# Three norms by token: column sums, roots and inverses on few columns, factors spread by products with the identity

**Trace summary.** The page is one execution under the profiler, slowest core; times in us unless marked ns, Lnnn a source line. Parts: engine busy times, 40 slices in busy tenths (PEclk is TensorE's granted clock), DMA queues, the critical chain, the costliest instruction groups (busy, mean ns, idle before and its releaser), DMA issues.

```text
span 1039.6 us, 14331 instructions
## 1 busy us (share of the span) xinstructions
PE 905.5 (87%) x6040; PEld 659.7 (63%) x6040; DVE 459.2 (44%) x806; ACT 352.4 (34%) x560; POOL 6.1 (1%) x13
## 2 busy tenths in 40 slices
PE   6999999999888957858676766999999989999997
PEld 6969978955246411413222231488999989999886
DVE  6799858511010010100101010198666676888852
ACT  5453474311010000100000010349565645656542
POOL 0000000000000000000000000000100000000000
PEclk9999999999899987978888896999999999999999
DMA  9775533989999999999999999972524245664551
GB/s 323 260 267 190 215 122 131 413 335 416 420 409 427 407 431 421 425 427 426 428 419 430 423 429 424 402 283 82 180 91 157 94 149 163 195 207 167 167 197 41
DMA packets 78333, 301.27 MB, mean 290 GB/s; under 512 B 4035, under 2 KB 30788, under 8 KB 62658
## 3 DMA queue, kind: packets, MB, share of 16 engines
q1 hardware_dynamic: 76624, 298.83, 73.1%
q10 hardware_dynamic: 1314, 1.07, 0.4%
q0 software_dynamic: 336, 0.53, 0.3%
HBM read 298.84 MB, written 1.05 MB: 288 GB/s over the span
## 4 chain that ended last, share of the span: by engine, by line
PE 57%; DMA 28%; DVE 8%; ACT 3%; SPq 1%; issue 1%; DVEq 0%; PEldq 0%; ACTq 0%
PE bank L1404 11%; DMA ring<-in_w_gate_e_dram 9%; DMA ring<-in_w_down_e_dram 8%; DMA ring<-in_w_up_e_dram 8%; PE bank L1071 7%; PE bank L1422 6%; PE bank L1295 3%; PE bank L1310 3%; PE bank L774 3%; PE bank L1129 3%; PE bank L683 2%; PE bank L710 2%; DVE big L1961 2%; DMA qvpr<-in_w_down_e_dram 2%; PE bank L1101 2%; PE bank L947 2%
## 5 line engine op out<-in xcount | busy, mean ns | idle before, releaser
L1071 PE MATMUL bank<-ring,big 128*32 128x512 f32 x768 | 163.9, 717 | 77.8 <-DMA ring<-in_w_up_e_dram 40.3
L1071 PEld LDWEIGHTS bank<-ring,big 128*32 128x32 f32 x768 | 38.9, 128 | 195.0 <-issue 91.1
L352 DVE TENSOR_TENSOR ring_parts<-ring,ring_parts 128x2048 fp32r<-128x2048 f32 (+1 forms) x54 | 118.8, 2248 | 37.1 <-ACT ring_parts L344 36.9
L344 ACT ACTIVATE ring_parts<-ring 128x2048 fp32r<-128x2048 f32 (+1 forms) x54 | 98.5, 1874 | 53.3 <-DMA ring<-in_w_up_dram 26.7
L1404 PE MATMUL bank<-mrg_parts,ring_parts 128*128 128x256 f32 x640 | 82.3, 281 | 0.0
L2248 DVE TENSOR_TENSOR xT<-bank,xT 128x512 f32<-128x512 f32 x32 | 22.1, 692 | 134.5 <-PE bank L1115 134.5
L1404 PEld LDWEIGHTS bank<-mrg_parts,ring_parts 128*128 128x128 f32 x640 | 78.5, 189 | 0.0
L2205 DVE TENSOR_TENSOR big<-big,const 128x128 f32<-128x128 f32 x14 | 3.5, 289 | 153.7 <-PE bank L1058 153.7
L1071 PE MATMUL bank<-hs,big 128*32 128x512 f32 x128 | 67.9, 683 | 0.0
L1101 PE MATMUL bank<-ring,big 128*32 128x512 f32 x336 | 46.0, 676 | 17.6 <-DMA ring<-in_w_down_e_dram 14.8
L1071 PE MATMUL bank<-qvpr,big 128*32 128x512 f32 x112 | 60.8, 695 | 0.6 <-DMA qvpr<-in_w_gate_e_dram 0.6
(11 more groups left out here) (417 smaller groups left out, 1623.4 us busy)
## 6 DMA issues: line engine op xcount, KB each, us to landing
ring<-in_w_up_e_dram SPq DMA_DIRECT2D x24, 2048.0 KB, 28.8
ring<-in_w_gate_e_dram SPq DMA_DIRECT2D x24, 2048.0 KB, 22.0
ring<-in_w_down_e_dram SPq DMA_DIRECT2D x17, 2048.0 KB, 21.1
ring<-in_w_in_dram SPq DMA_DIRECT2D x12, 2048.0 KB, 14.2
ring<-in_w_up_dram SPq DMA_DIRECT2D x22, 1024.0 KB, 7.3
ring<-in_w_down_e_dram SPq DMA_DIRECT2D x12, 1024.0 KB, 20.1
ring<-in_w_down_dram SPq DMA_DIRECT2D x5, 2048.0 KB, 8.2
ring<-in_w_out_dram SPq DMA_DIRECT2D x4, 2048.0 KB, 9.5
```

The lines of the kernel that those rows point to most:

```text
L344: signal(act.activation(pairs[stage][u % 3][0][:, part], raws[stage][u % 3][:, part], ACT.Copy), stage + "_hi")
L352: signal(eng.tensor_tensor(lo[:, part], raws[stage][u % 3][:, part], hi[:, part].bitcast(F32), ALU.subtract), name)
L1071: mm = pe.matmul(bank[part][CAP * j:CAP * j + CAP, :], xeT[:, c, CAP * j:CAP * j + CAP], w[j][c], start=(c == 0), stop=(c == DC - 1))
```

**Starting point.**

| | before |
|---|---|
| time, median of 3 runs | 1042.3 us (1041.31 to 1043.13) |
| span of the profiled execution, first to last instruction | 1039.6 us |
| busy: TensorE (PE) / VectorE (DVE) / ScalarE (ACT) | 905.5 / 459.2 / 352.4 us |
| mean granted clock of TensorE | 0.942 of full speed |
| HBM traffic | 288 GB/s over the span |
| chain that ended last, by engine | PE 57%, DMA 28%, DVE 8%, ACT 3% |

**Computes.**

```python
def rms_norm(x, g):
    y = xf * lax.rsqrt(jnp.mean(xf * xf, axis=-1, keepdims=True) + EPS)
    return (y * g.astype(jnp.float32)).astype(x.dtype)
...
        y = layer_norm(y, ln_g, ln_b)          # conformer_conv: 512 channels of a token
        return jax.nn.silu(y)
...
        q = rms_norm(q, q_norm_g[l])           # 256 tokens x 4 heads x 2 x 64
        k = rms_norm(k, k_norm_g[l])
...
        a = (p[:, :, 0] - lam * p[:, :, 1]).astype(v.dtype)
        o = rms_norm(o, subln_g) * (1.0 - lam_init)   # 256 tokens x 4 heads x 128
...
        merged = (gates[:, :, 0] * jnp.matmul(conv_out, w_conv_out[l])
                  + gates[:, :, 1] * jnp.matmul(attn_out, w_attn_out[l]))
        x = x + jnp.matmul(merged, w_out[l])
```

**Patch.** The keys' sums are taken as the queries' are: products with the squares as stationary operand leave 32 columns for queries and keys together, with the token on the partition. ScalarE takes one root of 32 columns and VectorE inverts these. A new function `spread` brings the factors back to the layout of the data: for each column of factors one product has this column, broadcast to 128 (or 64) stationary columns, as stationary operand and the 128x128 identity as moving operand, so that each partition of the bank gets the tokens' factors along the free axis. VectorE multiplies the data by the bank. The heads' norm (8 columns) and the convolution's (2 columns) go the same way. In TensorE's program the keys' spreading stands behind the first gate unit; the heads' sums behind the fifth product of the convolution's output, their spreading behind the sixth; the convolution's spreading between the last two gates. On VectorE the inverse of queries and keys moves ahead of the second gate unit's remainders. On ScalarE a load of the root's table and the heads' root move ahead of the squares of the memory. Waits on the semaphores that counted these steps become waits on the banks.

```diff
         turn[b] += 1
         place[u] = (b, turn[b])
 
+    sums = {("on", 0): ("osum", 0), ("var", 0): ("vsum", 0)}
     for i, u in enumerate(uses):
+        if u in sums:
+            put(sums[u], i % 8)
         if u is not None:
             put(u, i % 8)
     last = [(len(uses) + i) % 8 for i in range(8)]
...
         rs2 = [tiles["rs0"], tiles["rs1"]]
         st = sb("st", 128)
         w_f = sb("w_f", DC * 4)
-        q_norm = sb("q_norm", 49)
-        q_root, q_scale, q_neg, qk_gain = q_norm[:, 0:16], q_norm[:, 16:32], q_norm[:, 32:48], q_norm[:, 48:49]
+        q_norm = sb("q_norm", 65)
+        qk_root, q_root, k_root = q_norm[:, 0:32], q_norm[:, 0:16], q_norm[:, 16:32]
+        q_scale, q_neg, qk_gain = q_norm[:, 32:48], q_norm[:, 48:64], q_norm[:, 64:65]
         warm = sb("warm", 1)
         count_i = sb("count_i", 1, I32)
         bank = [ctx.enter_context(nc.psum_tensor(f"bank{i}", [P, 512], F32)) for i in range(8)]
...
             SQUARES[n] = squares_before
             squares_before += len(groups)
 
+        INVERSE = {"kn": 1, "var": 2, "on": 3}
         ROOTS = [(("n1", 0), T, D)] + [((k, i), 512, 64) for k in ("qn", "kn") for i in range(2)]
         ROOTS += [(("var", 0), T, 512), (("nmem", 0), T, D)] + [(("on", i), 512, P) for i in range(2)]
         ROOTS += [((k, 0), T, D) for k in ("n2", "nmix", "nffn")]
...
         memtok = att[:, 2048:4096].rearrange("p (t d) -> p t d", t=TT)
         mem_sq, mem_r, n2_r = st[:, 76:78], st[:, 78:80], st[:, 80:82]
         n1_sq, n1_r = st[:, 82:84], st[:, 84:86]
+        on_r, var_r = st[:, 86:94], st[:, 94:96]
         keys_w = spare[1].rearrange("p (k n) -> p k n", k=8)
         late_w = big[:, 1536:3584].rearrange("p (k n) -> p k n", k=8)
         g_row = const[:, CAT["dil_mask"][0]:CAT["gain_space"][1]]
...
                     linear(("gt", m), w, m % 4, hT)
 
             b = begin(pe, ("qn", 0))
-            pe.wait_ge(S["squares"], SQUARES["qn"] + 2)
-            for t in range(TT):
-                for h in range(4):
-                    mm = pe.matmul(b[:, 8 * t + 2 * h:8 * t + 2 * h + 2], sq[:, T * h + P * t:][:, 0:P], C("halves"),
-                                   start=True, stop=True)
+            for i, name in enumerate(("qn", "kn")):
+                pe.wait_ge(S["squares"], SQUARES[name] + 2)
+                for t in range(TT):
+                    for h in range(4):
+                        at = 16 * i + 8 * t + 2 * h
+                        mm = pe.matmul(b[:, at:at + 2], sq[:, 1024 * i + T * h + P * t:][:, 0:P], C("halves"),
+                                       start=True, stop=True)
             filled(mm, ("qn", 0))
-            for i in range(2):
-                b = begin(pe, ("kn", i))
-                pe.wait_ge(S["squares"], SQUARES["kn"] + i + 1)
-                filled(pe.matmul(b[:, :], C("blk64"), sq[:, 1024 + 512 * i:][:, 0:512], start=True, stop=True), ("kn", i))
+
+            def spread(use, factors):
+
+                b = begin(pe, use)
+                for at, r in factors:
+                    n = P // r.shape[1]
+                    for c in range(r.shape[1]):
+                        mm = pe.matmul(b[n * c:n * c + n, at:at + P], r[:, c:c + 1].broadcast_to([P, n]), ident,
+                                       start=True, stop=True)
+                filled(mm, use)
+
+            def key_factors():
+
+                pe.wait_ge(S["token_inv"], INVERSE["kn"])
+                for i in range(2):
+                    spread(("kn", i), [(T * h + P * t, k_root[:, 8 * t + 4 * i + 2 * h:][:, 0:2]) for h in range(2) for t in range(TT)])
 
             def block1_scores(h):
-                pe.wait_ge(S["qk_ready"], 2)
+                for i in range(2):
+                    copied(pe, ("kn", i))
                 for c in range(2):
                     scores(("s1", 2 * h + c),
                            [(a, b - a, qko[64 * c:64 * c + 64, h * T + t * P:h * T + t * P + P],
...
                             for t, (a, b) in enumerate(KEPT)])
 
             split_gates(0)
+            key_factors()
             split_gates(1)
             block1_scores(0)
             block1_scores(1)
...
                 mm = pe.matmul(b[:, 0:T], ones, big[:, (16 + c) * T:(17 + c) * T], start=(c == 0), stop=(c == 3))
             filled(mm, ("mu", 0))
             gates(13, 1)
-            norm_sum(("var", 0), sq[:, 1024:2048], 4)
-            gates(14, 2)
+            b = begin(pe, ("vsum", 0))
+            pe.wait_ge(S["squares"], SQUARES["var"] + 2)
+            for t in range(TT):
+                for c in range(4):
+                    mm = pe.matmul(b[:, t:t + 1], sq[:, 1024 + c * T + P * t:][:, 0:P], ones[:, 0:1], start=(c == 0), stop=(c == 3))
+            filled(mm, ("vsum", 0))
+            gates(14, 1)
+            pe.wait_ge(S["token_inv"], INVERSE["var"])
+            spread(("var", 0), [(P * t, var_r[:, t:t + 1]) for t in range(TT)])
+            gates(15, 1)
             freed.append(used[5])
             block1_scores(2)
             block1_scores(3)
...
                 scores(("o1", h), [(P * kt, T - P * kt, vtok[:, 512 * kt + P * h:][:, 0:P],
                                     sq[:, 512 * h + T * kt:][:, 0:T - P * kt], kt == 0, kt == 1) for kt in range(2)])
             linear(("co", 4), w_conv, 4, big[:, 16 * T:20 * T], 4)
+            b = begin(pe, ("osum", 0))
+            pe.wait_ge(S["squares"], SQUARES["on"] + 2)
+            for h in range(4):
+                for t in range(TT):
+                    mm = pe.matmul(b[:, 2 * h + t:2 * h + t + 1], sq[:, T * h + P * t:][:, 0:P], ones[:, 0:1], start=True, stop=True)
+            filled(mm, ("osum", 0))
+            linear(("co", 5), w_conv, 5, big[:, 16 * T:20 * T], 4)
+            pe.wait_ge(S["token_inv"], INVERSE["on"])
             for i in range(2):
-                b = begin(pe, ("on", i))
-                pe.wait_ge(S["squares"], SQUARES["on"] + i + 1)
-                filled(pe.matmul(b[:, :], ones, sq[:, 512 * i:512 * i + 512], start=True, stop=True), ("on", i))
-            for m in range(5, 8):
+                spread(("on", i), [(T * h + P * t, on_r[:, 4 * i + 2 * h + t:][:, 0:1]) for h in range(2) for t in range(TT)])
+            for m in range(6, 8):
                 linear(("co", m), w_conv, m, big[:, 16 * T:20 * T], 4)
             pe.wait_ge(S["mem_root"], 6)
             for i in range(4):
...
 
             w = u1024(pre_unit(pe, 1))
             for half in range(2):
-                pe.wait_ge(S["attn_out"], half + 1)
+                copied(pe, ("on", half))
                 for m in range(4):
                     b = begin(pe, ("ao", m)) if half == 0 else bank[PLACE[("ao", m)][0]]
                     for kk in (2 * half, 2 * half + 1):
...
 
                 w, n = {u: (w, n) for u, w, n in ROOTS}[use]
                 i = [u for u, _, _ in ROOTS].index(use)
-                read = {("var", 0): ("qk_ready", 1), ("on", 0): ("conv_z", 4), ("on", 1): ("qk_ready", 2),
-                        ("nmix", 0): ("attn_out", 2), ("nffn", 0): ("normed", 16)}
+                read = {("nffn", 0): ("normed", 16)}
                 if use in read:
                     act.wait_ge(S[read[use][0]], read[use][1])
                 b = arrive(act, use)
...
             for t in range(TT):
                 move(("v", t), vtok[:, 512 * t:512 * t + 512], 512)
             b = arrive(act, ("qn", 0))
-            emptied(act.activation(q_root, b[:, 0:16], ACT.Sqrt, bias=EPS, scale=1.0 / 64), ("qn", 0))
-            for i in range(2):
-                root(("kn", i))
+            emptied(act.activation(qk_root, b[:, 0:32], ACT.Sqrt, bias=EPS, scale=1.0 / 64), ("qn", 0))
             round_gates(2)
             gates(0, 4)
             gates(4, 4)
...
             square(big[:, 16 * T:20 * T], sq[:, 1024:2048], 1024)
             gates(13, 1)
             load_sqrt()
-            root(("var", 0))
+            b = arrive(act, ("vsum", 0))
+            emptied(act.activation(var_r, b[:, 0:2], ACT.Sqrt, bias=EPS, scale=1.0 / 512), ("vsum", 0))
             gates(14, 1)
             act.wait_ge(S["conv_z"], 4)
             signal(act.activation(sq[:, 1024:2048], big[:, 16 * T:20 * T], ACT.Sigmoid), "conv_sig")
...
             for h in range(4):
                 copied(act, ("o1", h))
             square(qko[:, 2048:3072], sq[:, 0:1024], 1024)
+            load_sqrt()
+            b = arrive(act, ("osum", 0))
+            emptied(act.activation(on_r, b[:, 0:8], ACT.Sqrt, bias=EPS, scale=1.0 / P), ("osum", 0))
             act.wait_ge(S["mem_in"], 16)
             for t in range(TT):
                 signal(act.activation(qko[:, D * t:D * t + D], memtok[:, t], ACT.Square, accum_out=mem_sq[:, t:t + 1]), "mem_root")
             act.wait_ge(S["mem_root"], 2)
             signal(act.activation(mem_r, mem_sq, ACT.Sqrt, bias=EPS, scale=1.0 / D), "mem_root")
-            root(("on", 0))
-            root(("on", 1))
             act.wait_ge(S["mem_root"], 4)
```

(37 more changed lines are left out.)

**After the run.** The kernel now needs 0.98% more time.

The changed kernel takes 1052.21 us (median of 4 runs, 1050.81 to 1055.28) against 1042.72 us for the kernel before (4 runs, 1041.31 to 1043.90): ratio 1.0098, 95% interval 1.0081 to 1.0115. The change makes the kernel 9.5 us slower. The profiled execution itself took 1052.21 us, its span is 1050.4 us, 10.8 us more than before. VectorE is busy 445.3 us instead of 459.2, TensorE 913.1 instead of 905.5: the work went down where the change meant it to, and the time went up.

The account below looks back on a forecast made before the run. VectorE was taken to set the pace in this stretch. Remainders 7.6 us late, convolution spreading plus 0.5 and heads plus 0.6 gave 1042.3 + 8.7 less a little slack, 1050.5 us, range 1046 to 1053.

Parts of the forecast that it names:

- the whole shift of the channel means: Second convolution: TensorE starts the channel means at 117.97 when the last tap ends; both move by VectorE's 7.6 us.
- Taking the two inverses away: Keys' norm on VectorE: two 512-column inverses of 3.35 us each go away, about 6.7 us.
- The factors are there only near 93 us: Behind first gate unit, ending near 89.3: spreading ends 93.0, last multiply 93.7, third unit's remainders 7.6 us after 86.11.
- VectorE has nothing else to do meanwhile: Before the keys' multiplies: in-order VectorE has no other work while waiting; remainders start 7.6 us late.
- The convolution's spread products cost 0.5 us, the heads' plus 0.6: TensorE: convolution's two spread products between gates, plus 0.5 us; heads gain 1.2, eight spread products cost 1.8, plus 0.6.
- The shift reaches the end, less a little slack: After the heads: chain through TensorE and expert weights' slots carries the shift to the end, 1042.3 + 8.7 less slack.
- The strongest way to the other side: Keys' factors ready in time: 6.7 us of inverses gained less some 4 us extra products, 1039 us; faster: chance 0.07.

**Why the prediction was right, and where its sizes were off.**

The forecast was 1050.5 us (1046 to 1053); the kernel took 1052.21 us, 9.5 us more than the 1042.72 us before. The main cause is the one forecast: the keys' factors come out of TensorE only behind the 96 products of the first gate unit, and VectorE, which works in order, stands still for them (9.82 us in the profile) with remainders and taps behind it that need nothing of the keys. When VectorE alone was given the remainders and eight taps ahead of the keys' multiplies (and the score maxima nine taps later), with TensorE's program unchanged, the kernel took 1046.56 us, at a ratio of 1.0048 (1.0033 to 1.0063) instead of 1.0098 (1.0081 to 1.0115). So the wait makes some 5 to 6 us (5.7 by the medians, 5.2 by the ratios), and TensorE's added work and its clock the rest.

That rest was not in the forecast. It took VectorE's lateness for the whole shift of the channel means and read TensorE as starting them at 117.97 us, the instant the last tap was done. But the first four of their eight products had started at 116.75 us, and TensorE had waited only 0.20 us for that tap. In the changed kernel these four start at 121.93 us, 5.2 us later by TensorE's own program, and the wait for the taps (3.51 us) adds 3.3 us. With the keys' norm alone changed, in an execution whose clock did not fall ahead of the means, the two parts are 2.0 and 3.3 us. At this joint, then, VectorE's order can give back 3.3 us; where the rest of the 5 to 6 us came from is not shown. One candidate is the clock behind the wait: with the keys' norm alone it fell at the means, and their last four products and the 16 behind them took 1.75 + 4.52 us instead of 1.13 + 3.45.

Point by point:

- *Taking the two inverses away saves 6.7 us of VectorE.* Right as busy time: two inverses of 3.35 us each became one of 0.35 us, and VectorE's busy time fell by 13.9 us in all. None of it reached the end. A shorter instruction gains nothing when the same engine then waits longer for its input.
- *The factors are there only near 93 us, and the third unit's remainders begin 7.6 us late, at 93.7.* In the profile they began at 94.61, 8.5 us late. The sum was near, two of its terms were not. The spread products were priced at 3.7 us, like the sums with two columns, and took 1.92: the price of one kind of narrow product was carried over to another. Each of these products shows as two records; a record of the spread products took 0.06 us, one of the sums 0.11. And the first gate unit was taken at the 11.7 us that it had before; in this execution it took 14.19, with the granted clock at 0.50 from 78 to 82 us. The two errors, minus 1.8 and plus 2.5 us, nearly cancelled, and that was luck. With the keys' norm alone changed, in the execution without this fall, the remainders began at 91.39, 5.3 us late.
- *VectorE has nothing else to do meanwhile.* Right of the program, not of the data: the roundings that the remainders need were done at 81.64 us, 13 us before VectorE took them up. The page "TensorE: Matmul & The Clock Gate" of the Trainium skill (section "Architectural detail: the array is 16× 32×32, not 1× 128×128") says that VectorE's queue is strictly first in, first out; the trace agrees, with 9.82 us of idle time in front of work that was ready.
- *The convolution's spread products cost 0.5 us, the heads' plus 0.6.* The convolution's took 0.44 us on the chain. The heads came out even: the shift was 9.0 us at the scores before them (140.19 against 131.19) and still 9.0 us behind them (173.56 against 164.61). With only these two norms changed the kernel took 1043.80 us, ratio 1.0009 (0.9997 to 1.0021).
- *The shift reaches the end, less a little slack.* It reaches the end: it was 8.5 us at the means and 10.8 us in the span. It runs through TensorE into the release of the slots in which the experts' weights land. The slack, for which half a microsecond was taken off without a row, does not show: the shift grew.
- *The strongest way to the other side, 1039 us (1039.6 by its terms), if the key factors were ready in time.* That way was not open. Even with the spread products moved ahead of the gate unit, so that the keys' multiplies found their factors at 82.85 us, the kernel took 1048.57 us, ratio 1.0049 (1.0033 to 1.0065). With 0.20 us of slack at the means TensorE's added products came through to the end, and the score maxima then waited 4.97 us, because both gate units stood ahead of the scores.

How much the clock adds stays open. The granted clock here stood at 0.50 or 1.00 in whole stretches of 2 us. The page "TensorE: Matmul & The Clock Gate" of the Trainium skill says in its section "What's actually happening" that TensorE's clock has two states, 1.2 and 2.4 GHz; the trace agrees. With the queries' sums moved between the value products, which breaks the run of 32 narrow records, the gate unit was back at 11.47 us in the profile and the kernel took 1049.93 us, but its ratio of 1.0061 (1.0041 to 1.0081) touches the interval of the changed kernel.

**What to carry to other kernels.**

An engine with spare time on average can still be the one that waits: before work is moved from VectorE to TensorE, look at where the result comes out in TensorE's order, and at what stands behind its first reader in the reader's order. If the producer can't come earlier, put independent work of the reader in front of the read; here that gave back 5 to 6 of 9.5 us with no instruction saved. Look at both engines where they meet: with 0.20 us of slack there, the products added on TensorE made it 2.0 us later even at the full clock, and this part stays when the reader no longer waits.

**What was not expected of the hardware.**

Narrow products can be followed by a fall of TensorE's clock although TensorE has hardly been idle. Behind 32 records with two columns each (3.5 to 4.0 us) the granted clock fell to 0.50 in the changed kernel, in the kernel before with the same sums added, and in the one with the spread products moved ahead. It stayed at 1.00 in the two other profiled kernels with the very same run, the one with the keys' part alone and the one with VectorE's order changed. Behind 16 such records it stayed at 1.00 in all three kernels that had them there. That the narrow products are the cause is not shown. In the kernel with the keys' part alone and in the one with the sums apart the clock fell after all, at the means, in front of which TensorE had stood idle (3.50 us in the former): 0.50 from 124 to 126 us in the former, 0.57 on the mean of 124 to 128 us in the latter. In the changed kernel it stayed at 1.00 there, behind 3.51 us of idle time. A third place, between 200 and 215 us, shows a fall in four of the eight profiled kernels (0.66 to 0.75 over 5 us). So the same stretch of TensorE's program meets a fall in one profile and not in another, and a single profile may show 2.5 us more or less for a stage: the first gate unit took 14.19 us in one and 11.47 us in three others.

The spread products with 64 stationary columns and a moving identity of 128 columns took 1.92 us for 32 records, 0.06 us each; those with 128 stationary columns took 0.11 us each (1.78 us for 16).
